# Feed-forward written out without loops, with its first two weight groups in exchanged halves of the weight ring

**Profiler page.** How to read it: one execution, slowest core, us unless ns; L and a number is a source line. 1 busy time by engine, 2 the same in 40 slices (tenths; PEclk the granted TensorE clock), 3 DMA queues, 4 the chain that set the end, 5 groups by cost and what they waited for, 6 DMA issues and landing times. The chain is left out here.

```text
span 2939.5 us, 44414 instructions
## 1 busy us (share of the span) xinstructions
PE 2728.8 (93%) x16695; PEld 2469.9 (84%) x16695; DVE 1316.4 (45%) x2840; ACT 932.4 (32%) x2105; POOL 826.9 (28%) x886
## 2 busy tenths in 40 slices
PE   4899997788899999999999989799999999999998
PEld 3666684566699899999999978578989999999998
DVE  6438998888433122222222265684412222222223
ACT  3345505566722211111111151595221111111110
POOL 7577721000022322222222067312222222222220
PEclk8999997899999999999999999999999999999999
DMA  4211132011211211111111013201011111111111
GB/s 135 71 37 58 56 127 93 28 39 33 76 44 30 65 50 44 43 43 43 44 45 50 14 59 102 72 28 44 29 44 44 44 43 44 43 44 44 44 44 61
DMA packets 90945, 154.56 MB, mean 53 GB/s; under 512 B 12240, under 2 KB 27472, under 8 KB 90640
## 3 DMA queue, kind: packets, MB, share of 16 engines
q1 hardware_dynamic: 72832, 128.74, 14.1%
q10 hardware_dynamic: 17936, 23.35, 2.3%
HBM read 127.13 MB, written 24.92 MB: 52 GB/s over the span
## 5 line engine op out<-in xcount | busy, mean ns | idle before, releaser
L813 PE MATMUL s_banks<-act_hi,ring_hi 128*128 128x352 f32 (+1 forms) x2496 | 825.1, 331 | 25.8 <-POOL ring_lo L1550 16.3
L815 PE MATMUL s_banks<-act_hi,ring_lo 128*128 128x352 f32 (+1 forms) x2496 | 818.4, 328 | 0.0
L814 PE MATMUL s_banks<-act_lo,ring_hi 128*128 128x352 f32 (+1 forms) x2496 | 818.0, 328 | 0.0
L1550 POOL TENSOR_TENSOR ring_lo<-raw,ring_hi 128x512 fp32r<-128x512 f32 x264 | 334.9, 1301 | 1232.8 <-ACT ring_hi L1380 1231.3
L813 PEld LDWEIGHTS s_banks<-act_hi,ring_hi 128*128 128x128 f32 x2496 | 471.5, 189 | 29.0 <-POOL ring_lo L1550 16.0
L814 PEld LDWEIGHTS s_banks<-act_lo,ring_hi 128*128 128x128 f32 x2496 | 473.4, 190 | 8.2 <-issue 7.6
L815 PEld LDWEIGHTS s_banks<-act_hi,ring_lo 128*128 128x128 f32 x2496 | 471.6, 189 | 0.0
L1950 DVE TENSOR_TENSOR silu_out<-silu_out,s_banks 128x384 f32<-128x384 f32 x132 | 70.2, 532 | 866.5 <-ACT silu_out L1394 866.4
L1961 DVE TENSOR_TENSOR xT<-xT,bank 128x352 f32<-128x352 f32 (+1 forms) x480 | 253.2, 531 | 191.9 <-PE bank L815 191.9
L1394 ACT ACTIVATE silu_out<-s_banks 128x384 f32<-128x384 f32 x132 | 62.5, 474 | 800.8 <-PE s_banks L815 800.7
L815 PE MATMUL bank<-hT_hi,ring_lo 128*128 128x352 f32 (+1 forms) x960 | 313.6, 327 | 0.0
(11 more groups left out here) (162 smaller groups left out, 3836.9 us busy)
## 6 DMA issues: line engine op xcount, KB each, us to landing
raw<-in_w_up SPq DMA_DIRECT2D x176, 256.0 KB, 3.0
raw<-in_w_down SPq DMA_DIRECT2D x88, 256.0 KB, 3.3
raw<-in_w_even SPq DMA_DIRECT2D x40, 256.0 KB, 2.7
raw<-in_w_out SPq DMA_DIRECT2D x32, 256.0 KB, 3.0
scratch_cq<-p_out ACTq DMA_DIRECT2D x18, 256.0 KB, 2.0
q_tok<-scratch_cq SPq DMA_DIRECT2D x9, 512.0 KB, 3.4
xT<-in_xT SPq DMA_DIRECT2D x8, 544.0 KB, 5.2
out_yT<-xT SPq DMA_DIRECT2D x8, 544.0 KB, 2.7
```

The costliest lines, as they stand in the source:

```text
L813: pe.matmul(out, w_hi, x_hi, start=first, stop=False)
L814: pe.matmul(out, w_hi, x_lo, start=False, stop=False)
L815: return pe.matmul(out, w_lo, x_hi, start=False, stop=last)
L1550: pool.tensor_tensor(ring_lo[:, sl + k, :], raw[:, k % 4, :], ring_hi[:, sl + k, :].bitcast(F32), ALU.subtract).then_inc(lo_done, 1)
```

**Starting point.**

| | before |
|---|---|
| median of 3 runs | 2938.79 us (2937.99 to 2939.99) |
| the profiled execution's own time | 2941.39 us |
| its span in the profile | 2939.5 us |
| TensorE matmuls busy | 2728.8 us, 93% of the span |
| VectorE busy | 1316.4 us, 45% |
| ScalarE busy | 932.4 us, 32% |
| GpSimd busy | 826.9 us, 28% |
| mean granted TensorE clock | 0.97 |

**Task.**

```python
hp = hp + mix_p                       # mix_p = heads @ w_out (1024 x 1024)
hp = hp + swiglu(rmsnorm(hp, norm_ffn[layer]), w_ffn_in[layer], w_ffn_out[layer])

def swiglu(x, w_in, w_out):           # w_in 1024 x 5632, w_out 2816 x 1024
    gate, up = jnp.split(x @ w_in, 2, axis=-1)
    return (jax.nn.silu(gate) * up) @ w_out
```

**Patch.** The loops of the feed-forward are written out on all engines (SyncE, TensorE, ScalarE, GpSimd, VectorE). Up 0 uses ring slots 8 to 15 in place of 0 to 7. In the last token cut of the output projection the output tiles are taken in the order 4, 5, 6, 7, 0, 1, 2, 3, so that the upper half is the one last read by product 19; the norm's squares follow that order. The slices of up 1 are split into slots 0 to 7 by ScalarE between the pieces of up 0, two after each of the first four pieces. The down weights of group 0 wait for all of up 0.

```diff
+        def up_slice(layer, g):
+            return ffn_slice[layer] + (8 + 12 * (g - 1) if g else 0)
...
-                eng.wait_ge(out_mm, 24 * layer + (20 if g in (OUT0, OUT1) else 24))
+                eng.wait_ge(out_mm, 24 * layer + (24 if g in (OUT0, OUT1) else 20))
...
+        def out_piece(v):
+            c, m = divmod(v, KT)
+            return c, (m + 4) % KT if c == 2 else m
...
@@ TensorE @@
-                                mm = mm3(pe, out, ring_hi[:, k, col:col + P], ring_lo[:, k, col:col + P],
+                                col, sl = 256 * part + P * f, 8 * peeled + k
+                                mm = mm3(pe, out, ring_hi[:, sl, col:col + P], ring_lo[:, sl, col:col + P],
...
-            with pe.Fori(0, (FGROUPS - 1) // 2) as it:
-                for half in range(2):
-                    i = it * 24 + (first + 8 + 12 * half)
-                    n = it * 12 + (ub + 6 * (half + 1))
-                    up((half + 1) % 2, n, i, False)
-                    down(half, n, i + 8, it * 48 + (db + 24 * half), False)
-            down(0, ub + 6 * FGROUPS, first + 8 + 12 * (FGROUPS - 1), db + 24 * (FGROUPS - 1), True)
+            for g in range(1, FGROUPS):
+                i, n = up_slice(layer, g), ub + 6 * g
+                up(g % 2, n, i, False)
+                down((g - 1) % 2, n, i + 8, db + 24 * (g - 1), False)
+            down(0, ub + 6 * FGROUPS, up_slice(layer, FGROUPS), db + 24 * (FGROUPS - 1), True)
...
@@ ScalarE @@
-                        wait_group(act, g0)
-                    ffn_hi(act, ffn_slice[layer], 0, 2, 2 * (v - 20))
+                        wait_group(act, g0 + 1)
+                    ffn_hi(act, ffn_slice[layer], 8, 2, 2 * (v - 20))
...
+            def second_up(q):
+                if q < 4:
+                    ffn_hi(act, up_slice(layer, 1), 0, 2, 2 * q)
+
+            wait_group(act, (OUT0, OUT1)[layer])
+            pieces(0, ub, fresh=(layer == 0), between=second_up)
+            for g in range(1, FGROUPS):
+                i = up_slice(layer, g)
+                act.wait_ge(upf_mm, ub + 6 * g)
+                if g > 1:
                     ffn_hi(act, i, 0, 8)
-                    act.wait_ge(dn_mm, it * 48 + (db + 24 * half))
-                    ffn_hi(act, i + 8, 8, 4)
-                    pieces((half + 1) % 2, it * 12 + (ub + 6 * (half + 1)))
+                    act.wait_ge(dn_mm, db + 24 * (g - 1))
+                ffn_hi(act, i + 8, 8, 4)
+                pieces(g % 2, ub + 6 * g)
...
@@ GpSimd @@
-                    ffn_lo(pool, ffn_slice[layer], 0, 2, 2 * (q - 10))
+                    ffn_lo(pool, ffn_slice[layer], 8, 2, 2 * (q - 10))
...
+            for g in range(1, FGROUPS):
+                ffn_lo(pool, up_slice(layer, g), 0, 8)
+                ffn_lo(pool, up_slice(layer, g) + 8, 8, 4)
+            ffn_lo(pool, up_slice(layer, FGROUPS), 8, 4)
```

More of the change, by code:

```diff
@@ L722, in load_ffn @@
             up(0, first)
-            with eng.Fori(0, (FGROUPS - 1) // 2) as it:
-                for half in range(2):
-                    i = it * 24 + (first + 8 + 12 * half)
-                    up(it * 2 + (half + 1), i)
-                    down(it * 2 + half, i + 8)
-            down(FGROUPS - 1, first + 8 + 12 * (FGROUPS - 1))
+            for g in range(1, FGROUPS):
+                up(g, up_slice(layer, g))
+                down(g - 1, up_slice(layer, g) + 8)
+            down(FGROUPS - 1, up_slice(layer, FGROUPS))
         def load_x(eng, c, k):
@@ L1066, in pe_out_project @@
             for v in range(24):
-                c, m = divmod(v, KT)
+                c, m = out_piece(v)
                 c0, w = CUTS[c]
@@ L1077, in pe_out_project @@
                 mm.then_inc(out_mm, 1)
-                if c and m == 0:
+                if c and v % KT == 0:
                     pe_norm_sum(pe, n_norm, c - 1)
-                if c and m == 1:
+                if c and v % KT == 1:
                     pe_norm_spread(pe, n_norm, c - 1)
@@ L1107, in up @@
                                     pe.wait_ge(lo_done, i + (k + 1))
-                                col = 256 * part + P * f
-                                mm = mm3(pe, out, ring_hi[:, k, col:col + P], ring_lo[:, k, col:col + P],
+                                col, sl = 256 * part + P * f, 8 * peeled + k
+                                mm = mm3(pe, out, ring_hi[:, sl, col:col + P], ring_lo[:, sl, col:col + P],
                                          act_hi[:, k, c0:c0 + w], act_lo[:, k, c0:c0 + w], k == 0, k == KT - 1)
@@ L1166, in norm_square @@
                 eng.wait_ge(sq_acc, 21 * n + 7 * c_ + max(k_, 1))
-            x = xT[:, k, c0:c0 + w]
+            x = xT[:, out_piece(q)[1] if n % 2 else k, c0:c0 + w]
             if n == 0:
@@ L1382, in act_ffn, with pieces @@
         def act_ffn(act, layer):
-            first = ffn_slice[layer]
             ub, db = 6 * FGROUPS * layer, 24 * FGROUPS * layer
-            def pieces(par, n, fresh=False):
+            def pieces(par, n, fresh=False, between=lambda q: None):
                 for q in range(6):
@@ L1396, in pieces @@
                     act.activation(h_hi(par, f)[:, c0:c0 + w], silu_out[:, q % 2, 0:w], ACT.Copy).then_inc(h_hi_made, 1)
[L1399 to L1405, removed]
+                    between(q)
+            def second_up(q):
[7 more added lines that the diff above has]
+                if g > 1:
                     ffn_hi(act, i, 0, 8)
-                    act.wait_ge(dn_mm, it * 48 + (db + 24 * half))
-                    ffn_hi(act, i + 8, 8, 4)
-                    pieces((half + 1) % 2, it * 12 + (ub + 6 * (half + 1)))
+                    act.wait_ge(dn_mm, db + 24 * (g - 1))
+                ffn_hi(act, i + 8, 8, 4)
+                pieces(g % 2, ub + 6 * g)
             act.wait_ge(dn_mm, db + 24 * (FGROUPS - 1))
-            ffn_hi(act, first + 8 + 12 * (FGROUPS - 1), 8, 4)
+            ffn_hi(act, up_slice(layer, FGROUPS), 8, 4)
             if layer == 0:
@@ L1963, in dve_ffn @@
             pieces(0, ub)
[L1964 to L1968, removed]
+            for g in range(1, FGROUPS):
+                pieces(g % 2, ub + 6 * g)
+                for v in range(24):
+                    add(v, db + 24 * (g - 1), False)
             if layer == 0:
```

**Outcome.** Change in run time: -1.2%.

The kernel after takes 2900.47 us (median of 5 runs, 2898.18 to 2905.58) against 2937.99 us before (median of 5, 2928.52 to 2939.99). The ratio is 0.9879, with a 95% interval of 0.9861 to 0.9898: 37.5 us by the medians. The range given was 2899 to 2920 us around 2906 us.

A forecast was written before the change was run, and what follows sets the result against it. TensorE was taken to bound the kernel where the change acts, so only places where it starts fewer matmuls give time. 2938.8 - 18 (handover) - 15 (loops) gives about 2906 us, range 2899 to 2920 us.

The forecast's parts named there:

- The handover: From up 0 to up 1 in both layers: 58 and 52 matmuls short, 9.4 and 8.5 us; all 18 us should go.
- The loops: 640 us windows: about 2 us lost in layer 0, 16 us in layer 1, read as jump back; some 15 go.
- The way to slower: Written-out code pays fetching pauses at 20 groups, 3.6 us each: 72 less 35 us, about 2975 us; slower by over 0.2%: 0.02.

**Why the prediction was right.**

The forecast was 2906 us (2899 to 2920 us) and faster with a chance of 0.95. The kernel went from 2937.99 to 2900.47 us, ratio 0.9879 (0.9861 to 0.9898). In this section, stretches are compared between traces from one matmul to the same matmul.

**The main cause.** TensorE bounds the feed-forward, and it stood still or ran at a lowered clock at two kinds of places, which the change removes. About 19 us come from the handover between the first two up groups, and about 16 us from the borders of TensorE's own loop. With the halves exchanged and all loops kept the kernel took 2921.23 us beside 2939.66 us before. With the loops written out and the old halves it took 2918.86 us. Together they give the result: the two handovers and the two layers' loops, compared by matmul, got 35.4 us shorter, and the medians lie 37.5 us apart.

**The handover, forecast at 18 us: right.** Before, both up groups used the lower half of the weight ring, so up 1's eight slices were split only once up 0 had ended, and TensorE waited for GpSimd, slice after slice. This stretch got 9.89 us shorter in layer 0 and 9.09 us in layer 1. It was read from the number of matmuls that start in 40 us (186 and 192 against 244 at the full rate), which counts the idle time and the lowered clock (0.87 and 0.96) together. The wait view alone shows about half of it, 4.0 and 5.6 us (kernel before, 950 to 990 and 2160 to 2200 us: us in total, times, longest):

```profile
PE s_banks L813 <- POOL ring_lo L1550: 4.0, 3, 3.5
PE s_banks L813 <- POOL ring_lo L1550: 5.6, 5, 3.5
```

ScalarE's extra work in up 0, two slices in 1.14 us at a time, fits: TensorE has no wait there afterwards.

**The loops, forecast at 15 of 18 us: right in size and in cause, and the cause was then only argued.** Layer 0's loops got 1.26 us shorter, layer 1's 15.13 us. The count behind the forecast took 3895 matmuls as the full number of 640 us. By its own rate, 440 in 72 us, it would have been 3911, and 5 us in place of 2 lost in layer 0; the kernel after starts 3890, so 3895 was near by judgement and not by that sum. The profile put the longer of the two pauses at a border down to GpSimd's `ring_lo`. That attribution is wrong: with TensorE's loop alone put back, the kernel took 2921.59 us and had the same pauses. With all other loops put back and TensorE written out it had none and came out at ratio 0.9881, where the kernel after has 0.9879. The fetch of TensorE's code after the jump back is what costs. Where it happens, three packets of TensorE's instruction queue come within 10 us of the border. TensorE starts nothing for 0.9 to 1.5 us, starts six matmuls, and starts nothing for 1.8 to 2.4 us again. At some borders its clock falls as well. The next rows are windows of the kernel before at the first three borders of layer 1 (us, then busy time and starts of PE, PEld, DVE, ACT and POOL, the granted clock, DMA share, GB/s). In the first, ten matmuls start 0.32 us apart, and 0.17 us apart again afterwards.

```profile
2324.00:2330.00 6.00, 4.85 (x19) 4.84 (x19) 0.00 (x0) 0.00 (x0) 3.05 (x3) 0.72 0.57 178
...
2465.00:2477.00 12.00, 9.76 (x48) 9.33 (x47) 2.11 (x4) 2.19 (x4) 4.99 (x4) 0.86 0.31 91
2611.00:2623.00 12.00, 9.66 (x56) 9.23 (x55) 2.26 (x5) 2.19 (x4) 4.99 (x4) 1.00 0.29 90
```

The granted clock of 0.72 is a mean of the two levels, 1.2 and 2.4 GHz; TensorE had stood still twice within the 4 us ahead. At the third border the clock stays at 1.00. Layer 1's four borders cost 15.1 / 4 = 3.8 us each on average. From one jump to the next its passes take 146.8, 146.5, 145.0 and 145.4 us, where an undisturbed pass of layer 0 takes 142.2: 4.6 and 4.3 us where the clock fell, 2.8 and 3.2 us where it didn't.

The Trainium skill, "Runtime: NRT & Kernel Launch", section "Instruction fetch mechanics", says that TensorE's instruction memory holds 2048 instructions and is filled in blocks of 256, and that a taken branch to a place outside the current window of two blocks has to fetch it before it goes on. The packets of 16 KB and the pauses of layer 1 agree with this. By the same rule every jump back over 7.06 blocks would have to fetch. Here the measurement decides otherwise: in layer 0 two borders pass without a packet and without a pause.

**What the prediction didn't explain: why layer 1 lost 16 us and layer 0 only 2.** It is where the body lies in its block of 256 instructions. A packet of the queue brings about one block: the kernel after fetched 132 packets for 33918 instructions. With TensorE's loop put back and 53 instructions put ahead of layer 1's loop, so that its 1808 instructions began at the same place in a block of 256 as layer 0's, layer 1's loops went from 731.08 to 715.51 us. With the two layers' places exchanged, layer 0's went from 577.69 to 592.15 us, with 39 blocks fetched in 640 us in place of 13. So nearly all of what writing out the loops gained, the other 53 instructions would have gained as well: that kernel, with TensorE still in a loop, took 2904.32 us, against 2921.59 us with the loop and without the 53. In a slow pass nine blocks come, so the whole body is fetched again, and in a fast one none. How the hardware decides what it keeps isn't settled; two places were tried, in both layers. Nor is it settled why now and then a single border pauses at the good place too, for 0.9 to 1.5 us.

**The way to slower, code that runs once pays for its fetching at every group, up to 2975 us: it doesn't happen.** The written-out kernel fetches 31 blocks in 640 us, one in 21 us, and starts 3890 matmuls in them, the full rate.

**The difference that is left.** The sum came out 5.5 us too slow. Of this 2.4 us are the terms (35.4 us compared by matmul, against 33), and 0.8 us the starting time (2938.8 us, where the five runs have 2937.99). The rest lies in the spread of the executions. By the terms alone the time would be 2902.6 us, which lies in the range as well.

**What to carry to other kernels.**

Two groups of weights that follow each other directly must not share a buffer; look at the first and the last turn of a software pipeline, where its usual order doesn't hold. What a stall costs TensorE is read from the matmuls that start in a window, not from the wait alone, since the clock can fall with it. When the body of TensorE's hardware loop is about as long as this one, 1808 instructions, look for packets of the instruction queue at its borders: write TensorE's loop out, or move its place, and leave the other engines' loops.

**What the runs showed of the hardware.**

- A loop body of 1808 instructions on TensorE passes most borders free or pays 2.8 to 6.2 us at each, depending on where it begins within a block of 256 instructions: 234 gave 1.2 to 1.3 us of loss for the stretch with its four borders (one or two of them paused for 0.9 to 1.5 us), 181 gave 15 to 17 us. With 234 most passes fetched nothing; with 181 the pass over 2322 to 2466 us fetched nine blocks. The same code and the same waits were there each time.
- A wait in the profile can be put down to an engine that had long been done. The pause of 1.55 us at the border was listed under GpSimd's slice, and was TensorE's own code.
- Instructions that only wait for a semaphore long reached aren't free on TensorE: 203 of them stand 0.11 us apart in the trace, 21.8 us in all, and made their stretch 13.7 us longer.
- A third handover is left in the kernel after: the last down group waits for its slices in each layer. TensorE's timeline after, layer 1:

```profile
2861.80 0.32 PE L822 MATMUL bank<-hT_hi,ring_lo 128*128 128x352 f32 x1
2864.28 0.41 PE L820 MATMUL s_banks<-hT_hi,ring_hi 128*128 128x384 f32 x1 [2.16 <-POOL ring_lo L1557]
...
2866.65 0.69 PE L820 MATMUL s_banks<-hT_hi,ring_hi 128*128 128x384 f32 x1 [1.60 <-POOL ring_lo L1557]
```

It is the same kind of wait as the one that the change removed, and both kernels have it.
